# The long convolution of an encoder trunk: its transform cut from two residues into four, with 64x64 matmuls and tokens in quarter order

### Which function is being tuned?

```python
def implicit_filters(feats, tau, w1, b1, fr1, w2, b2, fr2, w3):
    ...
    h = (h @ w3.astype(f32)).reshape(feats.shape[0], HYENA_ORDER, HYENA_WIDTH)
    ...
    return h / jnp.sum(jnp.abs(h), axis=0, keepdims=True)

def long_conv(z, h_spec, skip):
    L = z.shape[1]
    Z = jnp.fft.rfft(z.astype(jnp.float32), n=2 * L, axis=1)
    y = jnp.fft.irfft(Z * h_spec[None], n=2 * L, axis=1)[:, L // 2: L // 2 + L]
    return y.astype(z.dtype) + z * skip

def hyena_branch(u_cols, ...):
    u = short_conv(u_cols, conv_w, conv_b)          # three taps along the tokens
    parts = jnp.split(u, HYENA_ORDER + 1, axis=-1)
    ...
    z = parts[0]
    for n in range(HYENA_ORDER):                     # two orders
        z = parts[n + 1] * long_conv(z, h_spec[:, n], skip[n])
    return z

def reference(...):
    for l in range(DEPTH):
        ...
        merged = gates[:, :, 0] * (attn @ w_attn_branch[l]) + gates[:, :, 1] * (hy @ w_hyena_branch[l])
        x = x + merged @ w_out[l]
        x = x + expert_choice_ffn(rms_norm(x, norm2_w[l]), ...)
```

### What does the change do?

Tokens come in the order of their residue by four, so a transform has four residues of 64 tokens and 48 frequencies, each padded to 64. The matmuls are 64 rows by 64 columns and 256 channels wide, and four following ones lie on different quarters of the array; the two halves of a step's 512 channels fill the two halves of the partitions. VectorE does two levels of sums on either side instead of one. The pointwise products keep their number of columns, on 128 partitions instead of 96. The values stay in token-major form between the two orders; the first factor is transposed for it, and the result is transposed back. The filter is divided by its sum and gets the skip (at one tap) before its transform: TensorE spreads the sum over the partitions, VectorE takes the reciprocal over 512 columns, GpSimd multiplies. The attention half of the branch products and its gate are moved ahead, between the convolution's steps, in both layers; in layer 0 four gate products move ahead into the filter. The three-tap convolution has two instructions per tap, as neighbours in time lie a quarter apart. The load of the second half of layer 1's first weights waits for the filter's spectrum.

The diff, cut to its core:

```diff
-def sum_of_halves(L):
+def filter_normed(L):
     for it in range(4):
+        h = hflt[L][it % 2]
         pool.wait_ge(s["habs_act"], L * 4 + it + 1)
         nc.gpsimd.tensor_tensor(habs[L][:, 0:HW], habs[L][:, 0:HW], habs[L][:, HW:2 * HW],
                                 ALU.add).then_inc(s["habs_pool"], 1)
+        pool.wait_ge(s["hinv_dve"], L * 4 + it + 1)
+        nc.gpsimd.tensor_tensor(h, h, h_inv(L, it).unsqueeze(1).to_broadcast([P, SB, HW]), ALU.mult)
+        pool.drain()
+        pool.wait_ge(s["skip_in"], 32 * (L + 1))
+        row = h[SKIP_ROW:SKIP_ROW + 1, 0]
+        nc.gpsimd.tensor_tensor(row, row, skip_row(L, it), ALU.add).then_inc(s["hn_pool"], 1)
+        pool.drain()
...
+def quarter_products(src, b, r2):
+    for f in range(2):
+        a = C_F + (2 * r2 + f) * KP
+        for par in range(2):
+            k = slice(KP * par, KP * (par + 1))
+            for half in range(2):
+                m = mm(bank(b + par, CW, f * CW, rows=KP, row0=KP * half), cst[k, a:a + KP],
+                       src[k, r2, half * CW:(half + 1) * CW], start=True, stop=True)
+    return m
+def filter_spectrum(L, it, r2, bank0):
+    pe.wait_ge(s["hn_pool"], L * 4 + it + 1)
     if it >= 1:
...
+        pe.wait_ge(s["spec_dve"], L * 8 + 2 * (it - 1) + 1)
+    quarter_products(hflt[L][it % 2], bank0, r2).then_inc(s["dft_psum"], 1)
+def filter_sum(L, it, b):
     pe.wait_ge(s["habs_pool"], L * 4 + it + 1)
     if it >= 1:
...
+        pe.wait_ge(s["hinv_dve"], L * 4 + it)
+    mm(bank(b), ones.to_broadcast([P, P]), habs[L][:, 0:HW], start=True, stop=True).then_inc(s["hsum_psum"], 1)
...
+    def in_time(blocks, b0):
+        for r2 in range(2):
+            for k, ch in enumerate(blocks):
+                m = tp(bank(b0 + r2, P, k * P), uT[:, ch, r2 * P:(r2 + 1) * P], ident)
+        return m
...
+    def to_spectrum(it):
...
+        for r2 in (1, 0):
+            quarter_products(z_t[:, it % 2], 2 * r2, r2).then_inc(s["zf_psum"], 1)
     def from_spectrum(it):
...
+        for r2 in range(2):
+            for f in range(2):
+                for par in range(2):
+                    a = C_IF + ((2 * f + r2) * 2 + par) * KP
+                    for half in range(2):
+                        k = slice(KP * half, KP * (half + 1))
+                        c0 = (4 * f + 2 * r2 + par) * CW
+                        m = mm(bank(5 + half, CW, r2 * CW, rows=KP, row0=KP * par), cst[k, a:a + KP],
+                               yf[k, c0:c0 + CW], start=f == 0, stop=f == 1)
+        m.then_inc(s["y_psum"], 1)
+    def back_to_channels(c):
...
+        for half in range(2):
+            for j in range(2):
+                for r2 in range(2):
+                    m = tp(bank(half, P, (2 * j + r2) * P),
+                           x1T[:, c, r2, half * CW + j * P:half * CW + (j + 1) * P], ident)
+        m.then_inc(s["back_psum"], 1)
...
+    def own_sum(it):
         if it == 0:
             pe.wait_ge(s["sig_act"], 1)
-        filter_sum(0, it, 2, 0)
+        filter_sum(0, it, 2)
+    def own_spectrum(it):
+        for r2, b in ((1, 3), (0, 5)):
+            filter_spectrum(0, it, r2, b)
     if L == 0:
         filter_time(0, 0)
         next_gates()
+        own_sum(0)
+        filter_time(0, 1)
+        next_gates()
         for it in range(3):
...
+            own_spectrum(it)
+            own_sum(it + 1)
+            if it < 2:
+                filter_time(0, it + 2)
+            else:
+                z_transposed(0)
+            next_gates()
+        own_spectrum(3)
     else:
         z_transposed(0)
         next_gates()
-        z_transposed(1)
-    next_gates()
+    z_transposed(1)
+    if L == 0:
+        next_gates()
     to_spectrum(0)
     next_gates()
+    x1_transposed(0)
     next_gates()
+    x1_transposed(1)
     to_spectrum(1)
     next_gates()
+    if L > 0:
+        next_gates()
     from_spectrum(0)
     next_gates()
-    z_transposed(2)
     next_gates()
     to_spectrum(2)
     next_gates()
+    next_gates()
+    if L > 0:
+        next_gates()
     from_spectrum(1)
     next_gates()
-    z_transposed(3)
-    next_gates()
+    if L == 0:
+        next_attn()
+    else:
+        next_gates()
     to_spectrum(3)
-    next_gates()
+    if L == 0:
+        next_attn()
+    else:
+        next_gates()
+        next_gates()
+    next_attn()
     from_spectrum(2)
-    next_gates()
-    branch(0, 0)
-    next_gates()
-    next_gates()
+    next_attn()
+    if L > 0:
+        next_attn()
+    back_to_channels(0)
+    next_attn()
+    next_attn()
     from_spectrum(3)
-
-    branch(1, 0)
-    branch(0, 1)
-    branch(1, 1)
-    for i in range(2, DB):
-        branch(i, 0)
-        branch(i, 1)
+    next_attn()
+    if L > 0:
+        next_attn()
+    back_to_channels(1)
+    next_attn()
+    for i in range(DB):
+        branch(i)
...
-    stt(uT[:, ch, 1:S], bank(pb, S - 1), vec[:, V_CW + ch:V_CW + ch + 1], uT[:, ch, 1:S],
-        ALU.mult, ALU.add)
+    before, after = (vec[:, V_CW + 48 * k + ch:V_CW + 48 * k + ch + 1] for k in range(2))
+    stt(uT[:, ch, KP:S], bank(pb, S - KP), before, uT[:, ch, KP:S], ALU.mult, ALU.add)
+    stt(uT[:, ch, 1:KP], bank(pb, KP - 1, S - KP), before, uT[:, ch, 1:KP], ALU.mult, ALU.add)
     dve.drain()
-    stt(uT[:, ch, 0:S - 1], bank(pb, S - 1, 1), vec[:, V_CW + 48 + ch:V_CW + 49 + ch],
-        uT[:, ch, 0:S - 1], ALU.mult, ALU.add).then_inc(s["conv_dve"], 1)
+    stt(uT[:, ch, 0:S - KP], bank(pb, S - KP, KP), after, uT[:, ch, 0:S - KP], ALU.mult, ALU.add)
+    stt(uT[:, ch, S - KP:S - 1], bank(pb, KP - 1, 1), after, uT[:, ch, S - KP:S - 1],
+        ALU.mult, ALU.add).then_inc(s["conv_dve"], 1)
...
+def quarters(even, odd, diff, dst):
+    def part(f):
+        return slice(f * CW, (f + 1) * CW)
+    def both(j):
+        return dst.rearrange("p (f j c) -> p f j c", f=2, j=4)[:, :, j]
+    def halves(t):
+        return t.rearrange("p (f c) -> p f c", f=2)
+    by_eighth = dst.rearrange("p (k c) -> p k c", k=8)
+    return part, both, halves, by_eighth
+def spectrum_sums(even, odd, diff, dst, waits, read, done):
+    part, both, halves, by_eighth = quarters(even, odd, diff, dst)
+    waits(1)
     for f in range(2):
...
+        tt(diff[1][:, part(f)], even[1][:, part(1 - f)], odd[1][:, 1 - f], ALU.subtract)
+    if done:
+        dve.drain()
+    tt(both(3), halves(even[1]), odd[1], ALU.add)
+    waits(0)
+    tt(both(1), halves(even[0]), halves(odd[0]), ALU.add)
+    tt(diff[0], even[0], odd[0], ALU.subtract).then_inc(s[read], 1)
+    dve.drain()
+    tt(both(0), both(1), both(3), ALU.add)
+    tt(both(2), both(1), both(3), ALU.subtract)
+    dve.drain()
+    tt(by_eighth[:, 1:8:6], halves(diff[0]), halves(diff[1]), ALU.add)
+    m = tt(by_eighth[:, 3:6:2], halves(diff[0]), halves(diff[1]), ALU.subtract)
+    if done:
+        m.then_inc(s[done], 1)
...
+def filter_inverse(L, it, b):
     dve.wait_ge(s["hsum_psum"], L * 4 + it + 1)
...
+    recip(h_inv(L, it), bank(b)).then_inc(s["hinv_dve"], 1)
+def filter_parts(L, it, b):
+    def waits(par):
+        dve.wait_ge(s["dft_psum"], L * 8 + 2 * it + 2)
+        dve.wait_ge(s["hodd_act"], L * 8 + 2 * it + 2 - par)
+    dst = spec[L][:, it]
+    diff = f_odd[L][:, 0:HW], f_odd[L][:, HW:2 * HW]
+    odd = diff[0], dst.rearrange("p (f j c) -> p f j c", f=2, j=4)[:, :, 3]
     dve.drain()
-    recip(hinv[:, k:k + 4], hsum[:, k:k + 4])
-    tt(hskip[:, k:k + 4], hsum[:, k:k + 4], vec[:, V_SKIP + k:V_SKIP + k + 4], ALU.mult)
-    dve.drain()
+    spectrum_sums((bank(b), bank(b + 1)), odd, diff, dst, waits, "spec_dve", "spec_dve")
...
     if L == 0:
         decayed(0, 0)
...
+        filter_inverse(0, 0, 2)
+        for it in range(3):
+            decayed(0, it + 1)
+            filter_inverse(0, it + 1, 2)
+            filter_parts(0, it, 5)
+        filter_parts(0, 3, 5)
     def sums(it):
+        def waits(par):
+            dve.wait_ge(s["zf_psum"], L * 8 + 2 * it + 2)
+            dve.wait_ge(s["odd_act"], L * 8 + 2 * it + 2 - par)
+        dve.drain()
+        diff = prod[:, 0:HW], prod[:, HW:2 * HW]
+        odd = diff[0], prod[:, 2 * HW:3 * HW].rearrange("p (f c) -> p f c", f=2)
+        spectrum_sums((bank(0), bank(1)), odd, diff, zs, waits, "b_dve", None)
+    def products(it):
+        filt = spec[L][:, it]
+        filt_f, z_f, y_f = [[t[:, f * D:(f + 1) * D] for f in range(2)] for t in (filt, zs, prod)]
+        dve.drain()
+        tt(prod, zs, filt, ALU.mult)
         dve.drain()
         for f in range(2):
...
+            tt(z_f[f], z_f[f], filt_f[1 - f], ALU.mult)
         dve.drain()
-        tt(terms[:, :], ab[:, :], filt, ALU.mult)
+        tt(y_f[0], y_f[0], y_f[1], ALU.subtract)
+        dve.drain()
+        tt(y_f[1], z_f[0], z_f[1], ALU.add)
+    def spectrum(it):
+        part, both, halves, by_eighth = quarters(None, None, None, yf)
+        y = prod.rearrange("p (f j c) -> p f j c", f=2, j=4)
+        plus = zs[:, 0:D].rearrange("p (f j c) -> p f j c", f=2, j=2)
```

(149 more changed lines are left out.)

269 lines of the change are left out of this document (113 added, 156 removed).

### What did one profiled run look like?

One profiled execution on the slowest core, in us unless ns is written; L12 is line 12 of the kernel. 1 busy time (PEld: TensorE's weight loads), 2 busy tenths in 40 slices (PEclk: granted clock), 3 DMA queues, 4 the chain that ended last, 5 costly groups with the idle time before them and its releaser, 6 DMA issues.

```text
span 1954.0 us, 22376 instructions
## 1 busy us (share of the span) xinstructions
PE 1562.5 (80%) x9738; PEld 877.7 (45%) x9738; DVE 561.0 (29%) x1102; ACT 251.6 (13%) x582; POOL 45.8 (2%) x24
## 2 busy tenths in 40 slices
PE   9999999886656675568899999998857566566767
PEld 6687688432222232223365887884313222222323
DVE  3654782211211121123335456612111111111211
ACT  3333210200000000001122432102000000000000
POOL 0300100000000000000003000000000000000000
PEclk9999999987887788789999999999988778877889
DMA  7622046699999999999972224277999999999998
GB/s 301 233 91 87 1 199 242 275 392 430 426 434 429 434 430 432 438 429 422 427 328 87 92 107 184 103 305 310 431 432 438 433 427 428 436 430 435 428 431 365
DMA packets 28221, 643.87 MB, mean 330 GB/s; under 512 B 3040, under 2 KB 4576, under 8 KB 7392
## 3 DMA queue, kind: packets, MB, share of 16 engines
q1 hardware_dynamic: 26960, 638.41, 77.5%
q10 hardware_dynamic: 1168, 4.07, 0.5%
HBM read 641.42 MB, written 1.05 MB: 329 GB/s over the span
## 4 chain that ended last, share of the span: by engine, by line
PE 51%; DMA 45%; DVE 2%; issue 1%; DVEq 1%; ACT 0%; SPq 0%; ACTq 0%
DMA region<-w_down_dram 42%; PE ps L1046 11%; PE ps L630 7%; PE ps L693 6%; PE ps L800 6%; PE ps L866 3%; PE ps L973 2%; DMA ring<-w_gbu_dram 2%; PE ps L656 2%; PE ps L783 1%; PE ps L716 1%; PE ps L671 1%; PE ps L772 1%; DMA region<-w_down_last_dram 1%; PE ps L535 1%; PE ps L598 1%
## 5 line engine op out<-in xcount | busy, mean ns | idle before, releaser
L973 PE MATMUL ps<-ring,region 128*32 128x384 f32 (+1 forms) x2842 | 288.3, 536 | 173.9 <-DMA ring<-w_gbu_dram 173.9
L1046 PE MATMUL ps<-region,late 128*32 128x512 f32 x1320 | 219.7, 790 | 146.7 <-DMA region<-w_down_dram 143.0
L973 PEld LDWEIGHTS ps<-ring,region 128*32 128x32 f32 x2842 | 117.8, 124 | 336.5 <-DMA ring<-w_gbu_dram 192.9
L1046 PEld LDWEIGHTS ps<-region,late 128*32 128x32 f32 x1320 | 57.6, 140 | 287.8 <-issue 283.6
L630 PE MATMUL ps<-xnT,ring 128*128 128x256 f32 x768 | 178.3, 380 | 4.3 <-DVE region L1429 2.6
L1811 DVE TENSOR_TENSOR region<-region,ps 128x256 f32<-128x256 f32 x32 | 13.5, 421 | 514.9 <-PE ps L973 514.9
L630 PEld LDWEIGHTS ps<-xnT,ring 128*128 128x128 f32 x768 | 140.6, 190 | 23.9 <-DVE region L1429 4.4
L1823 DVE COPY region<-ps 128x512 f32<-128x512 f32 x30 | 20.7, 692 | 344.6 <-PE ps L1046 344.6
L1070 PE MATMUL ps<-region 128*128 128x512 f32 x208 | 100.4, 615 | 19.4 <-issue 19.4
L973 PE MATMUL ps<-region 128*32 128x384 f32 (+1 forms) x1224 | 102.5, 463 | 2.2 <-DMA region<-w_ga_dram 2.2
L693 PE MATMUL ps<-xnT,ring 128*128 128x256 f32 x384 | 86.8, 380 | 0.0
(11 more groups left out here) (256 smaller groups left out, 1566.4 us busy)
## 6 DMA issues: line engine op xcount, KB each, us to landing
region<-w_down_dram SPq DMA_DIRECT2D x28, 5632.0 KB, 32.3
ring<-w_gbu_dram SPq DMA_DIRECT2D x28, 4928.0 KB, 33.3
region<-w_ga_dram SPq DMA_DIRECT2D x14, 6336.0 KB, 36.9
ring<-w_ga_dram SPq DMA_DIRECT2D x11, 6336.0 KB, 36.2
ring<-units_dram SPq DMA_DIRECT2D x26, 2048.0 KB, 8.1
region<-units_dram SPq DMA_DIRECT2D x8, 2048.0 KB, 11.7
ring<-w_ga_dram SPq DMA_DIRECT2D x2, 4288.0 KB, 20.7
ring<-w_ga_dram SPq DMA_DIRECT2D x4, 2112.0 KB, 10.6
```

What stands on the lines that cost most here:

```text
L973: m = mm(bank(b, QW[j], rows=CAP, row0=CAP * j), xs[:, i, q * CAP:(q + 1) * CAP], row[:, c0:c0 + QW[j]], start=i == 0, stop=i == DB - 1)
L1046: m = mm(bank(c, rows=CAP, row0=CAP * j), hT[:, b * P + CAP * j:b * P + CAP * (j + 1)], wd[:, CT * b + j, c * 512:(c + 1) * 512], start=b ...
```

### What were the times without the change?

| stretch of the profiled execution (us) | what | TensorE busy | VectorE busy | granted clock | DMA share |
|---|---|---|---|---|---|
| 98 to 200 | layer 0, attention | 101.39 | 48.19 | 1.00 | 0.23 |
| 200 to 233 | layer 0, filter, first transform | 33.00 | 24.07 | 1.00 | 0.00 |
| 233 to 298 | layer 0, convolution | 65.00 | 52.88 | 1.00 | 0.45 |
| 298 to 350 | layer 0, branch products | 52.00 | 9.68 | 1.00 | 0.49 |
| 391 to 960 | layer 0, experts | 396.92 | 100.93 | 0.84 | 1.00 |
| 1060 to 1177 | layer 1, attention | 115.00 | 62.48 | 1.00 | 0.31 |
| 1177 to 1261 | layer 1, convolution | 84.00 | 59.66 | 1.00 | 0.26 |
| 1261 to 1313 | layer 1, branch products | 52.00 | 9.68 | 1.00 | 0.78 |
| 1313 to 1954 | layer 1, experts | 441.85 | 99.77 | 0.85 | 0.98 |

### Did it help?

The kernel now needs 2.6% more time.

The changed kernel took 2006.3 us (2005.24 to 2007.82) against 1957.26 us: a ratio of 1.0255, with a 95% interval of 1.0241 to 1.027. It is 49 us slower, where 1961 us with a range of 1945 to 1973 had been forecast.

A forecast was written before the change was run, and what follows sets the result against it. The prediction took TensorE to bound the kernel where the change acts, with VectorE close behind. Its terms, -7 (layer 1) + 11 (layer 0) + 3 (three-tap convolution) - 1.5 (last filter step), gave about +5 us: 1961 us, range 1945 to 1973.

The forecast's parts named there:

- The filter as a loop of about 11 us per step, some 48 us instead of 31: Layer 0's filter: decay, absolute value, GpSimd's sum, spread sum, reciprocal and parts loop; four gate products fill 14 us.
- Layer 0's loss: Layer 0's filter and convolution: VectorE sets the pace and the filter's loop lengthens, losing about 11 us.
- 1.5 us saved in the experts by the shorter last filter step: The split filter's last step gets shorter, which was to save 1.5 us.
- TensorE full in layer 1, and about 7 us won there: Layer 1: 76 us of gate and attention products beside the transforms keep TensorE full, winning about 7 us.
- Transforms did get cheaper as forecast: TensorE's transforms: four 64x64 tiles side by side, from 3.43 us and 3.57 us back to about 1.75 us each.
- VectorE's chain: Layer 0's convolution: VectorE sets about 83 us, where transforms spanned 71 us from first to last.
- The three-tap convolution with split instructions: The three-tap convolution, split into more instructions, was to cost about 3 us.
- The strongest case on the other side: Layer 0's loops overlap better and TensorE stays full: some 15 us won over both layers, 1942 us; faster had chance 0.27.

### Why was the prediction wrong?

It leaned to the right side, slower, and named the right place in layer 0, but forecast +5 us where +49 came. By stretches of the profiled executions, 50.6 us apart: 25.9 us came from layer 0's filter and convolution, 19.6 from layer 0's experts, all of it in the last three, 4.0 from layer 1's convolution, 1.7 from the stretches ahead of the two convolutions, and layer 1's experts took 0.6 less.

**The main cause** is the normalisation of the filter, moved ahead of its transform. There it forms a serial chain over VectorE, ScalarE, GpSimd and TensorE, some 15.5 us per step, with a reciprocal of 3.36 us. With the normalisation left out and all else of the change kept, the kernel took 1959.66 us instead of 2006.3, 0.15% above the kernel before (1956.86). With the reciprocal alone made a copy it took 1986.1, with GpSimd's scaling and skip alone out 2000.5 (one run), and with the second level of sums alone out of the filter 1993.0. So the links come one after the other, the reciprocal is the longest single one, and none of those tried alone explains the loss. The absolute value, GpSimd's sum and the spread sum were left out only together with the rest; their share is read from the trace.

**The filter as a loop of about 11 us per step, some 48 us instead of 31.** The loop was named rightly, its links too; it took some 15.5 us per step and 64 us in all. The reciprocal was mis-sized: with 5.6 us of sums, 1.4 of decay, 1.06 and 1.26 us of absolute value and GpSimd's sum, the 11 us left under 2 us for the spread sum and the reciprocal, and the reciprocal alone took 3.36, 2.67 more than a copy. Four times 2.67 us are 10.7 of the 16 us that were missing; with a copy in its place layer 0 was 12.8 us shorter from filter to output projection. A step took 4.5 us more than forecast. Behind the 2.67 us of the reciprocal, 0.7 us are a sum of VectorE that was held up beside GpSimd (1.42 us instead of 0.69); with GpSimd's scaling and skip left out it took 0.69, and two steps came out 0.65 and 0.74 us shorter. About 1 us more is TensorE at a lower granted clock, which is read from the trace and was not tested: the spread sum of the step from 211 to 226.5 us took 2.07 us at a clock of 0.50, where 1.07 was the shortest, and over the whole filter the clock was 0.89, where it was 1.00 before. Layer 0's loss was forecast as 11 us and came to 25.9; the difference lies in the filter.

**1.5 us saved in the experts by the shorter last filter step.** The prediction counted the last filter step alone, in the last expert of layer 0; from that step's transform to layer 1's first matmul 15.8 us went by where it had been 16.6. What it put at nothing is the same chain in the two experts ahead, on TensorE's own path, and there layer 0's experts lost their 19.6 us. The down products of these two waited 6.84 and 7.75 us for VectorE's sums and the reciprocal. The weights of the following experts are asked for when TensorE has let go of those before, and the requests for three down products moved from 31.3 and 37.4 us apart to 47.0 and 47.7. Transfers had been busy all the time at 426 GB/s; they fell to 365. So the transfers hid TensorE's waits only as long as the requests still came early enough. With the reciprocal made a copy the requests were 44.4 and 41.5 us apart; with the normalisation out they were 33.8 and 35.3, and layer 0's output projection and experts were back at 647.0 us against 647.4 before.

**TensorE full in layer 1, and about 7 us won there.** Layer 1's convolution lost 4.0. Transforms did get cheaper as forecast: 32 instructions in 1.89 us instead of 3.57. The Trainium skill, "TensorEngine Tiling (Array Packing)", section Tiling Modes, gives four independent tiles for 64x64; the trace agrees, as 16 products of 256 columns take 1.89 us where eight of full size take 3.46. But the attention products that were to fill TensorE alternate between two banks, and VectorE emptied one only behind its last spectrum. TensorE waited 6.56 us, and the 32 matmuls behind it took 10.09 us instead of 7.17. With three of VectorE's attention gates taken ahead of its last spectrum, layer 1's convolution and branch products took 133.8 us, 5.7 less than in the changed kernel and 1.7 less than before the change. So this wait is half of the 11 us between 7 won and 4 lost. The other half is read from the trace and was not tested: there are three waits of 0.7 to 0.8 us for the gates' sigmoids, one of 1.2 us for ScalarE's copies ahead of the first transform, and, with the gates taken ahead, one of 2.38 us for VectorE's last spectrum.

**What held.** VectorE's chain was forecast to span 83 us in layer 0 from the first transform to the last one back, and spanned 81.8. The three-tap convolution with split instructions was put at 3 us and cost at most 1.7. The strongest case on the other side, with TensorE full in both layers and 1942 us, needed layer 0's loops to overlap; even with the filter's normalisation left out, TensorE was busy for only 109 of 121 us in layer 0's convolution.

### What carries over to other kernels?

Before a reduction and a division are moved ahead of the work that they scale, add up the whole round trip through the engines, with a row for each operation at its real width: a reciprocal of 4 columns in 0.18 us says nothing of one of 512. Then look for every place where the same chain runs again, inside a loop that transfers bind too: ask how long after the last request the next one may come. Work that is to fill TensorE's waits has to be free of the engine for which it waits: count its banks, and who empties them when.

### What did the runs show of the hardware?

The reciprocal took 3358 ns for 512 columns and 178 ns for 4: some 6.3 ns per column, six times the 1.05 ns that products add per column (2288 ns for 2048, 1218 for 1024). The Trainium skill, "VectorE: DVE Perf Modes", section "First, the fixed hardware budget", calls it an iterative divide with a repeat count of 8; the trace agrees in kind, at six times the time per column.

In three turns VectorE's first sum with both inputs in SBUF took 1.42 us instead of 0.69, each time while GpSimd's addition ran (216.98 to 218.23 us, the sum from 217.37 to 218.79); in the fourth, with GpSimd idle, it took 0.69. The Trainium skill, "SBUF — State Buffer", section "Who interferes with whom", says that a VectorE instruction with two SBUF inputs contends with a GpSimd instruction that reads SBUF; the trace agrees, and the sums that read PSUM beside GpSimd's multiplication took their usual 0.68 us. With GpSimd's scaling and skip left out of the kernel, the same sum took 0.69 us in all four turns.

TensorE's granted clock fell behind some of its waits in layer 0's filter and not behind others. Two transforms of the changed kernel each came behind a wait of 2.57 us:

```profile
206.41 3.54 PE L556 MATMUL ps<-region,consts 64*64 64x256 f32 x32 [2.57 <-POOL region L471]
...
218.28 1.96 PE L556 MATMUL ps<-region,consts 64*64 64x256 f32 x32 [2.57 <-POOL region L471]
```

The granted clock was 0.54 during the first and 1.00 during the second. Behind a wait of 4.19 us the spread sum took 2.07 us at a clock of 0.50, the lower of its two levels, where the shortest took 1.07. So a wait of TensorE can cost more than its length, and in this filter it did so in some of the turns.
